# Block transposes on VectorE in place of TensorE products, an eleventh weight place and two late loads, in an eight-core decoder trunk

### What does this kernel compute?

```python
x = x + hybrid_mixer(rmsnorm(x, norm_mix), ...)             # w_in 1024 x 8712, four branches, gates, w_out
x = x + memory_cross_attention(rmsnorm(x, norm_xa), mem, norm_mem, wq, wkv, wo)
x = x + squared_relu_mlp(rmsnorm(x, norm_mlp), w1, w2)      # 1024 -> 4096 -> 1024
out = rmsnorm(x, norm_f)
...
m = rmsnorm(mem, norm_mem)                                  # cross-attention: 256 memory tokens
k, v = split(m @ wkv, 2)
...
a = where(strict, einsum(kb, k) * decay, 0)                 # delta rule: chunks, 4 heads
sol = triangular_solve(a + I, rhs)                          # unit lower triangular
```

### What does the change do?

- `block_diagonals` and `solved_back` go from PE; DVE transposes `a_twice` into `lhs` with one 32x32-block transpose of 128x1024, and brings the solution back with a copy into block order, a block transpose of 128x512 and a copy. ACT's two copies of `lhs` go.
- DVE makes `a_tok` ahead of its copies into `a_twice`. The squares of the keys go to `lhs` and `sig`, since the tile `buf[3]` is no longer theirs.
- `ring` has eleven places. `buf[3]`, which holds squares of x early on, is lent for unit 14 alone (free at `sq_sum`), so POOL clears it for its later use after unit 14 is used and not after `k_root`. `rows` is no place any more, and the first units of the later lent places are set anew.
- `norm_mem` becomes columns: `mem` is scaled by its root alone, and the eight weights per partition are applied where `mem_t` (ACT, eight copies of 128x128 for one of 128x1024, twice) and `pm_t` (ACT four of 128x128 for one of 128x512, DVE a product for a copy) leave PSUM. The broadcast load is 512 KB smaller.
- `resid` and `norm_f` lie in `rows` over the weights of the gating unit's norm, so ACT issues their loads (256 KB each) after `vn_ready`, and DVE waits for them before the first residual.

```diff
-RING = 10
+RING = 11
...
-LENT = [(RING + end("kv"), end("gate_o") - 1),
+LENT = [(RING - 1 + end("kv"), RING - 1 + end("kv")),
+        (RING + end("kv"), end("gate_o") - 1),
         (RING + 1 + end("pool_vg"), end("xk", 4) - 1),
...
+        (RING + 2 + end("gate_c", 4), None),
+        (RING + 3 + end("gate_c", 6), None),
+        (RING + 3 + end("proj_c", 2), None),
+        (RING + 4 + end("gate_o", 2), None), (RING + 5 + end("gate_o", 2), None),
+        (RING + 5 + end("proj_a"), None), (RING + 6 + end("proj_a"), None),
+        (RING + 7 + end("proj_a"), None)]
...
-            lent_free = [(unit_done, end("kv")), (s["v_t"], HEADS), (s["lv_t"], 2 * HEADS), (s["lv_p"], 2 * HEADS),
-                         (s["mem_ready"], 2), (s["s_mm"], 2 * (NC - 1)),
+            lent_free = [(s["sq_sum"], 1), (unit_done, end("kv")), (s["v_t"], HEADS), (s["lv_t"], 2 * HEADS),
+                         (s["lv_p"], 2 * HEADS), (s["s_mm"], 2 * (NC - 1)),
...
             with_history(0, a_tok).then_inc(s["branch_tr"], 1)
-            pe.wait_ge(s["a_diag"], HEADS)
-            block_diagonals(0)
             pool_vg(range(2, 5))
-            block_diagonals(1)
             pool_vg(range(5, KT))
             value_tokens()
...
             pool_weights()
-            solved_back()
             gate_p([3, 4])
             level_products(0, 32)
...
-            pool.wait_ge(s["k_root"], 1)
+            pool.wait_ge(unit_done, RING + end("kv"))
             g.memset(buf[:, 3, :], 0.0).then_inc(s["pool_made"], 1)
...
-            for dst, src in ((resid, x_own), (norm_f, norm_f_d)):
-                act.dma_start(dst[:, :], src).then_inc(s["late_in"], 16)
...
-            for n in range(2):
-                act.wait_ge(s["diag_t"], n + 1)
-                copy(lhs[:, n, :], ps[:, 4 + n, :], "a_diag")
...
+            act.wait_ge(s["vn_ready"], 1)
+            for dst, src in ((resid, x_own), (norm_f, norm_f_d)):
+                act.dma_start(dst, src).then_inc(s["rows_in"], 16)
             gate_sigmoid(1)
...
+            dve.wait_ge(s["a_diag"], HEADS)
+            done(v.transpose(lhs[:, :, :].rearrange("p n t -> p (n t)"), sig[:, 0:2, :].rearrange("p n t -> p (n t)")))
             for i in range(31):
-                if i % 16 == 0:
-                    dve.wait_ge(s["a_diag"], HEADS + i // 16 + 1)
...
-            dve.wait_ge(s["diag_t"], 3)
-            done(v.tensor_copy(x_c.rearrange("p h c t -> p (h c) t"), ps[:, 6, :].rearrange("p (t m) -> p m t", m=16)))
+            dve.sem_inc(s["solved"], 1)
+            done(v.tensor_copy(prod.rearrange("p (k r) -> p k r", r=32), solved.rearrange("p r k -> p k r")))
+            done(v.transpose(solved_t, prod))
+            done(v.tensor_copy(x_c.rearrange("p h c t -> p (h c) t"), solved_t.rearrange("p (t m) -> p m t", m=16)))
             v.transpose(buf[:, 4, HALF:D], buf[:, 4, 0:HALF]).then_inc(s["x0"], 1)
...
-                    v.scalar_tensor_tensor(out=mem[:, mt, :], in0=mem[:, mt, :], scalar=norm[:, 14 + mt:15 + mt],
-                                           in1=row("norm_mem", D), op0=ALU.mult, op1=ALU.mult).then_inc(s["mem_ready"], 1)
+                    v.tensor_scalar(mem[:, mt, :], mem[:, mt, :], norm[:, 14 + mt:15 + mt], None, ALU.mult).then_inc(s["mem_ready"], 1)
...
+            dve.wait_ge(s["rows_in"], 16 * 3)
             residual("out")
```

More of the change, by code:

```diff
@@ L114 @@
 _at = 0
-for _name, _n in [("norm_mix", 8), ("norm_xa", 8), ("norm_mlp", 8), ("conv_w", 4 * TAPS), ("conv_b", 4),
+for _name, _n in [("norm_mix", 8), ("norm_mem", 8), ("norm_xa", 8), ("norm_mlp", 8), ("conv_w", 4 * TAPS), ("conv_b", 4),
                   ("ln_a_g", 4), ("ln_a_b", 4), ("dn_w", 48), ("pool_s", 4), ("eps6", 1), ("eps5", 1),
@@ L124 @@
 _at = 0
-for _name, _n in [("a_log", 4), ("dt_bias", 4), ("gm_g", MIX), ("gm_b", MIX), ("dn_g", P), ("norm_mem", D)]:
+for _name, _n in [("a_log", 4), ("dt_bias", 4), ("gm_g", MIX), ("gm_b", MIX), ("dn_g", P)]:
     ROWS[_name] = _at
@@ L156, in trunk @@
         small = sb("small", [P, 20, 16])
-        resid = sb("resid", [P, HALF])
-        norm_f = sb("norm_f", [P, HALF])
+        resid, norm_f = rows[:, 8:8 + HALF], rows[:, 8 + HALF:8 + D]
         wbd, bd_rows = sb("wbd", [P, KT, 8]), sb("bd_rows", [P, P])
@@ L170, in trunk @@
         lhs = sb("lhs", [P, 2, HALF])
+        k_junk = lambda h: (lhs[:, h, :] if h < 2 else sig[:, h, :]).rearrange("p (c t) -> p c t", c=NC)
         level_t = lhs[:, :, :].rearrange("p n (h c t) -> p (n h) c t", h=2, c=NC)
@@ L189, in trunk @@
         late_ring = sb("late_ring", [P, 3, 2 * D])
-        places = ([ring[:, n, :] for n in range(RING)] + [mem_buf[:, 1, :], buf[:, 0, :], buf[:, 6, :], buf[:, 4, :], rows[:, 8:8 + 2 * D]]
+        places = ([ring[:, n, :] for n in range(RING)] + [buf[:, 3, :], mem_buf[:, 1, :], buf[:, 0, :], buf[:, 6, :], buf[:, 4, :]]
                   + [buf[:, n, :] for n in (2, 5, 3)] + [late_ring[:, n, :] for n in range(3)])
@@ L530, in with_history @@
                 return t.transpose(hist_part(ps[:, bank, :]), src[:, 2 * P:3 * P], ident)
[L532 to L549, removed]
             def value_tokens():
                 pe.wait_ge(s["v_silu"], HEADS)
-                pe.wait_ge(s["a_diag"], HEADS + 2)
+                pe.wait_ge(s["a_ready"], HEADS)
                 for h in range(HEADS):
@@ L649, in level_products @@
                     pe.wait_ge(*((s["x_q64"], 4 + h + 1) if lv else (s["x0"], 1)))
+                    if lv == 0 and h == 0:
+                        pe.wait_ge(s["v_tok"], HEADS)
                     for c in range(NC):
@@ L816, in _ @@
             pe.wait_ge(s["xq_feat"], 2)
-            pe.wait_ge(s["mem_t"], 2)
+            pe.wait_ge(s["mem_t"], 2 * KT)
             for g in range(2):
@@ L1139, in mem_copy @@
                 act.wait_ge(s["mem_tt"], mt + 1)
-                copy(mem_t[:, :, mt * P:(mt + 1) * P], ps[:, 4 + 2 * mt:6 + 2 * mt, :].rearrange("p b (k t) -> p (b k) t", t=P),
-                     "mem_t")
+                for k in range(KT):
+                    copy(mem_t[:, k, mt * P:(mt + 1) * P], ps[:, 4 + 2 * mt + k // 4, k % 4 * P:(k % 4 + 1) * P], "mem_t",
+                         col("norm_mem", k))
             mem_copy(0)
@@ L1182, in _ @@
             for g in range(2):
-                pair_copy(g, pm_t, 4 + 2 * g, s["pair_tr"], 2 * g + 5, "pair_t_act")
+                act.wait_ge(s["pair_tr"], 2 * g + 5)
+                for k in range(MT):
+                    ins = a.activation(pm_t[:, g, k * P:(k + 1) * P], ps[:, 4 + 2 * g, k * P:(k + 1) * P], ACT.Copy,
+                                       scale=col("norm_mem", k))
+                ins.then_inc(s["pair_t_act"], 1)
             for g in range(2):
```

39 lines of the change are left out of this document (17 added, 22 removed).

### What did one profiled run look like?

How to read it: one execution, slowest core, us unless ns; L and a number is a source line. 1 busy time by engine, 2 the same in 40 slices (tenths; PEclk the granted TensorE clock), 3 DMA queues, 4 the chain that set the end, 5 groups by cost and what they waited for, 6 DMA issues and landing times.

```text
span 346.1 us, 5359 instructions; the slowest of 8 cores (340.4 to 346.1 us)
## 1 busy us (share of the span) xinstructions
PE 300.1 (87%) x2239; PEld 159.8 (46%) x2239; DVE 141.5 (41%) x343; ACT 111.8 (32%) x225; POOL 46.2 (13%) x71
## 2 busy tenths in 40 slices
PE   0799999997399999898999899899999999675664
PEld 0488888655256554553555333266643333121111
DVE  0767988978388007857455111032201000000002
ACT  1784174377009555340403512142212112000001
POOL 0000000001000798985000000000000000000000
PEclk9999999999879999999999999999999999999999
DMA  7998999399905999999999999999999999999991
GB/s 168 328 345 269 277 336 347 104 269 331 335 22 202 303 319 339 342 331 349 346 347 344 347 299 304 357 345 336 351 342 347 345 341 340 297 356 342 351 350 41
DMA packets 16008, 105.06 MB, mean 304 GB/s; under 512 B 1904, under 2 KB 2416, under 8 KB 3952
## 3 DMA queue, kind: packets, MB, share of 16 engines
q1 hardware_dynamic: 14832, 101.50, 87.6%
q10 hardware_dynamic: 1152, 3.22, 3.4%
HBM read 104.45 MB, written 0.26 MB: 303 GB/s over the span
## 4 chain that ended last, share of the span: by engine, by line
PE 58%; DMA 23%; DVE 8%; ACT 6%; issue 3%; SPq 1%; DVEq 0%; ACTq 0%
PE ps L361 20%; DMA ring<-wall 20%; PE ps L405 4%; PE ps L400 4%; PE ps L397 4%; DMA buf<-x_t 3%; PE ps L475 3%; PE ps L354 3%; PE ps L850 2%; PE ps L824 2%; PE ps L872 2%; PE ps L483 1%; PE ps L857 1%; PE ps L727 1%; ACT buf L1078 1%
## 5 line engine op out<-in xcount | busy, mean ns | idle before, releaser
L397 PE MATMUL ps<-x_hi,w_hi 128*128 128x512 f32 x64 | 26.5, 414 | 10.8 <-ACT w_hi L960 10.8
L361 PE MATMUL ps<-ring,h_last 128*64 128x512 f32 x128 | 30.3, 599 | 0.0
L361 PE MATMUL ps<-ring,lhs 128*64 128x512 f32 x120 | 27.2, 596 | 0.4 <-DVE lhs L1582 0.4
L1575 DVE TENSOR_TENSOR resid<-resid,ps 128x256 f32<-128x256 f32 x6 | 2.3, 418 | 60.2 <-PE ps L361 60.2
L361 PE MATMUL ps<-ring,buf 128*64 128x512 f32 x72 | 17.4, 604 | 10.8 <-DMA ring<-wall 10.8
L400 PE MATMUL ps<-x_lo,w_hi 128*128 128x512 f32 x64 | 26.1, 409 | 0.1
L950 POOL TENSOR_TENSOR tap_tmp<-a_feat,cols 128x256 f32<-128x256 f32 x31 | 19.6, 632 | 27.2 <-DVE buf L1383 24.8
L952 POOL TENSOR_TENSOR a_conv<-tap_tmp,a_conv 128x256 f32<-128x256 f32 x30 | 22.4, 747 | 2.4
L397 PEld LDWEIGHTS ps<-x_hi,w_hi 128*128 128x128 f32 x64 | 12.5, 196 | 13.9 <-ACT w_hi L960 11.3
L1274 DVE SCALAR_TENSOR_TENSOR buf<-buf,cols 128x509 f32<-128x509 f32 (+2 forms) x24 | 18.4, 765 | 0.9
L960 ACT ACTIVATE buf<-ps 128x512 f32<-128x512 f32 (+1 forms) x16 | 8.5, 541 | 29.0 <-PE ps L354 12.6
(11 more groups left out here) (288 smaller groups left out, 491.1 us busy)
## 6 DMA issues: line engine op xcount, KB each, us to landing
ring<-wall SPq DMA_DIRECT2D x63, 1024.0 KB, 18.9
buf<-wall SPq DMA_DIRECT2D x18, 1024.0 KB, 28.4
late_ring<-wall SPq DMA_DIRECT2D x6, 1024.0 KB, 33.6
rows<-wall SPq DMA_DIRECT2D x3, 1024.0 KB, 32.5
buf<-x_t SPq DMA_DIRECT2D x4, 512.0 KB, 10.7
mem_buf<-wall SPq DMA_DIRECT2D x2, 1024.0 KB, 13.1
rows<-rows_d ACTq DMA_DIRECT2D x1, 1088.0 KB, 15.3
ring<-wall SPq DMA_DIRECT2D x2, 512.0 KB, 8.7
```

The costliest lines, as they stand in the source:

```text
L361: ins = t.matmul(ps[e * 64:e * 64 + 64, bank, :], left, w[:, e * HALF:(e + 1) * HALF], start=first, stop=last)
L397: t.matmul(ps[:, n % HEADS, :], w, x_hi[:, k, :], start=k == 0, stop=False)
```

### How long did it take before?

| | us |
|---|---|
| median of three runs | 346.77 (345.69 to 347.79) |
| the profiled execution's own time | 348.09 |
| its span, slowest core (core 5) | 346.1 |
| spans of the eight cores | 340.4 to 346.1 |
| PE busy in the span | 300.1 (87%) |
| DVE, ACT, POOL busy | 141.5, 111.8, 46.2 |
| data moved by the core's DMA queues | 105.06 MB, mean 304 GB/s |

### What did the forecast say?

The weight stream was taken to set the end. Lost stream time falling from 6.0 to 2.5 and 12.0 to 1.0 us, plus 1.55 for bytes, summed to -16.05: 332.0 profiled, 330.7 median; range 326 to 334.2, chance 0.80.

### Did it help?

Change in run time: -4.2%.

The changed kernel took **332.12 us** in the median of four runs (331.61 to 333.88); the kernel before, on the same chip, 347.20 (345.69 to 347.79). The ratio is 0.958, 95% interval 0.953 to 0.963. The profiled execution took 332.3 us.

What follows compares the result with a forecast made beforehand.

Steps and rivals of the forecast that it cites:

- The bound: The weight stream sets the end: when it stops being interrupted, and how many units are left then.
- PE between the batches: PE around the pool_vg batches: unit 9 comes free 11.4 us earlier, at 90.6, units 10 and 11 12.6 earlier, at 95.6.
- all four terms: PE's savings there: `a_tok` wait -2.5 us, first 64 block products with their pause -6.6, low clock -2.3, second 64 -1.2.
- issue hole: PE's 5.03 us pause marked "issue" within the first 64 block products, from 88.04 to 94.61 us; forecast to go with them.
- The rival that it stays: Another cause makes PE pause among the block products; releases come 7.3 us later, 337.7 us in all; chance 0.08.
- The reading of the packet: A 16 KB instruction packet arriving in PE's 5 us pause was read as PE outrunning its instruction supply.
- Second hole: Weight stream from 85 to 111 us, 182 GB/s: 12.0 us lost to late pool_vg releases, 1 expected to remain, bounds 0 and 3.
- First hole: Weight stream from 60 to 70 us, waiting for kv products: 6.0 us lost, 2.5 expected to remain, bounds 0 and 3.
- Bytes: The `norm_mem` load is 0.52 MB smaller, worth -1.55 us at 338 GB/s; the moved late loads neither gain nor cost.
- The chain to `x0`: DVE's block transpose (1.42 us) and substitution give `x0` at 112.2 us; PE asks at 116.8, a margin of 4.6.
- Third hole: Rival: the blocks stage after `x0` gains nothing, lent places come free at old times, 2.4 us lost, 333; chance 0.07.
- low clock: Rival: PE's clock falls while it waits for data, w1 or w2 units take 3.68 us, not 1.84; 374 us; chance 0.03.

Runs made afterwards that it cites:

- The blocks alone: Kernel before with only the block transposes moved to DVE and `a_tok` made early; undisturbed cores 332.1 us against 343.4, on another chip 338.8 against 346.9.
- e6_early_loads: Changed kernel with the loads of x_own and norm_f issued once more ahead of the weights; undisturbed cores 329.0 us, ratio 0.958 to the kernel before.
- e7_ten_transposes: Changed kernel with the 128x1024 block transpose on DVE done eleven times, not once; undisturbed cores 332.1 us, +2.7, ratio 0.968 to the kernel before.
- e3_atok_late: Changed kernel with the two `a_tok` products put back behind DVE's four copies; undisturbed cores 333.4 us, +4.0, ratio 0.969 to the kernel before.

### Why was the prediction right, and where it was not?

- *The bound.* Right. The chain ends in a weight DMA and the products of the last units, and what moved the end in every experiment was when the stream stood.
- *PE between the batches.* Right in all four terms. The third batch ends at 95.8 for 95.6 forecast. The issue hole goes with the products, and comes back with products that compute nothing; spread, they leave 0.24 us of it at most. The rival that it stays fell. The reading of the packet was right: each hole ends 1.0 to 1.5 us behind one. Only its place was misread, eleven records from the products' end and not two dozen. The Trainium skill's rule in "Runtime: NRT & Kernel Launch", section Instruction fetch mechanics, that fetching is hidden behind dispatch, is not borne out by these rows: 3.2 to 4.1 us of hole in which, as far as the profile shows, PE waited for nothing but instructions.
- *Second hole.* 11.0 us were to go (12.0 less 1.0); 11.7 went on the profiled cores, 9.3 between the medians of eight cores. The blocks alone close it.
- *First hole.* This step failed, as the prediction put it: "I take 2.5 us for what is left of 6.0", bounds 0 to 3. 5.7 are left (6.5 to 72 us, by the table). The step took all the lost time to lie in the hole, and the removed loads as 3.1 us by their bytes. But the rows between 10 and 60 us ran at 316 GB/s before and run at 337 now, 3.1 us that were no hole and so in no term. The stream came through sooner, and stood in the same hole from the same time: the units issued ahead of the release have all landed by 62.8 us before (core 5) and 63.2 after (core 3). Over the whole stretch from 10 to 72 us the loss went from 9.9 to 6.6 us, by 3.3, and the sum had 3.5: it held because two units more were ahead of one fixed release, 6.2 us, less the 3.1 of the loads left out there. The place of the gain was wrong, not the term's size. Of the two marks that the prediction set for this, a share of 0.7 from 60 to 70 us and no hole of 3 us left, both failed.
- *That the holes are separate terms* was wrong too, without harm here: closing the first by 2.7 us more opened the second by 2.5.
- *Bytes.* 1.55 forecast; 1.3 on the profiled cores by the windows, 1.7 by the 105.06 and 104.49 MB of the two pages. That the end moved by it isn't shown: 0.52 MB put back ahead of the first hole cost nothing (`e6_early_loads`). The late loads landed at 145 and 149 us on core 3 and were first used at 196, so nothing waited for them, as forecast.
- *The chain to `x0`.* The block transpose took 1.24 (1.42 taken, bounds 0.71 to 1.42), `x0` came at 112.6 for 112.2, PE asked at 116.7 for 116.8. ACT's added copies: its busy time rose from 111.8 to 114.5, 2.7 net of the two copies that went, where 13.8 bounded the added ones.
- *Third hole and low clock.* The third hole didn't come: 0.3 us lost from 111 to 200. The clock behind 200 was 0.99 in the mean, but behind one wait for a weight it did fall, to 0.70 from 285 to 290 us on core 3, where two units took 5.51 us for the 3.65 of the two ahead of them. The stream ran at 354 GB/s meanwhile, so nothing was lost by it. `e7_ten_transposes` shows the third hole when it is forced, and what covers it: some 5 us, where I had reckoned with 13.6 less 2 to 4. That figure was a median of landings over the whole kernel; by this run the lead near 130 us is smaller.

The sum, 332.0 for the profiled execution, met 332.3; against the median 330.7 met 332.1, since the changed kernel's profiled execution lay at its median and not 1.3 us above. That the sum came within 0.3 us is partly luck: 0.7 more from the second hole, against 0.2 less each from the first term and the bytes and some 0.7 more lost elsewhere, most of it behind 111 us. The range's upper end was added up wrongly: both holes at their bounds make 333.2, not 334.2; the result lies inside either way.

### What carries over to other kernels?

When weights stream through a ring of places, price an edit by what it does to the date of each release: here 4 to 9 us of late releases were about 4 to 7 us at the end. Holes of such a stream are not terms of a sum, since one closed early opens the next at the following release; follow the releases in order, and count the stretches of low rate ahead of a hole as well. And look for pieces of a hundred and more very short instructions on the engine that releases: the first such piece cost 1.3 to 5.0 us of idle on the eight cores and a lower clock behind it, not only its own 1.2 us, while the second, behind a packet that had come in time, cost its 1.3 us alone.

### What did the runs show that I had not expected?

- TensorE's granted clock falls behind a wait of 2.46 us: 0.52, near the 1.2 GHz level, between 88.7 and 91.6 us in `e3_atok_late`, and 12 records of line 474 take 2.83 us where they take 1.52 without the wait.
- The hole comes behind the same matmul record, the 117th from the `a_tok` transposes, on every core of three kernels and on two of a fourth, whatever that record computes, and ends 1.0 to 1.5 us behind an instruction packet. In the kernel before it is 3.1 to 5.0 us on the three cores where the 117 records took 1.2 us, and 1.3 to 3.5 on the five where they took 1.7 to 1.8.
- 1.05 MB of broadcast and own-row loads took more of the stream than their bytes: the tenth weight unit landed at 53.7 us with them and at 49.3 without (medians of eight cores), 4.4 us for 3.1 by bytes. With 0.52 MB put back (`e6_early_loads`) it landed at 51.3, 2.0 us for 1.55.
